# Expert weights through four landing buffers, copied into a ring of twelve by ScalarE

## The chip, the core and the metric

The kernel runs on one core of one Trainium2 chip. The metric is the device time of one execution in microseconds (us). Five engines run their own instruction streams and meet at semaphores: TensorE (PE; its weight loads are PEld), VectorE (DVE), ScalarE (ACT), GpSimd (POOL) and SyncE (SP), which here only issues DMAs.

## The reference, cut to what matters

Two transformer blocks over 512 tokens of width 1024, all in fp32. The first block mixes tokens, attends to a memory and ends in a mixture of 32 experts, four per token; the second has two kinds of attention and a gated feed-forward. The change touches the experts:

```
logits = hf @ w_router + b_router;  top_v, top_i = top_k(logits, 4);  top_w = softmax(top_v)
for each expert e, for the tokens xb that chose it:
    gu   = xb @ w_gate_up[e] + b_gate_up[e]          # w_gate_up[e]: 1024 x 2048, 8 MB
    gate = min(gu[:, :1024], 7); up = clip(gu[:, 1024:], -7, 7)
    out  = ((up + 1) * gate * sigmoid(1.702 * gate)) @ w_down[e] + b_down[e]   # w_down[e]: 4 MB
    y[token] += top_w * out
```

The 32 experts' weights are 384 MB, and all of them pass through the core once.

## The kernel before

The program has three stretches: dense layers (0 to about 398 us), the experts (about 398 to 1427 us), and the second block.

**Chunks and the ring.** Each expert is 12 chunks of 1 MB (`CW` = 2048 fp32 on each of 128 partitions): 8 of gate and up, 4 of down. I number the chunks 0 to 383 in the order in which SP loads them and TensorE uses them. Expert 0's gate/up is 0 to 7. Then come turns of twelve: turn i uses chunks 12i+8 to 12i+15 (gate/up of expert i+1) and 12i+16 to 12i+19 (down of expert i). Turn 30 ends with chunk 379, and chunks 380 to 383 (down of expert 31) close the stage. The ring `m_slot` has `RING` = 12 slots. SP's `moe_loads` waits until TensorE has used chunk c-12 (`m_used`) and then loads chunk c into the slot that this frees. TensorE waits for the load itself (`m_raw`).

**The other engines' turn.** Every engine works through its own list in order. In turn i:

- ACT (`moe_scalar`): evacuates the bias of expert i+1 (`bias_evacuate`), applies Silu to expert i+1 (`gate(i+1)`, which DVE awaits as `m_glu`), and, when TensorE has finished the down chunks of expert i, scales and evacuates its output (`y_evacuate`, to `ye`).
- POOL: gathers the tokens of expert i+2 (`xg`) once DVE has their indices, then scatter-adds the rows of expert i (`ye` into `x_rows`).
- DVE: selects slots for expert i+2; computes its indices (`indices`), which waits until the scatter of expert i-1 has landed; `swiglu(i+1)`, whose last step waits for `m_glu`; `pick_row(i+2)`; transposes the gathered tokens (`x_transpose(i+2)`, `xe`); transposes the activations (`act_transpose(i+1)`, `act_t`).
- TensorE: `gate_up_open(i+1)` at the head of turn i waits for `m_pick` and `m_x` of expert i+1, which DVE gave in the turn before.

**Memory.** While the experts run, the dense layers' buffers are idle: `raw` (3 slots of 8 KB per partition) and the split copies `hi` and `lo` (3 each) hold ring slots 0 to 8, and `xt_hi` the other three. The tiles `x` and `hbuf` and part of `xt_lo` are not used by the ring.

## Time and profile before

| | us |
|---|---|
| median of 3 runs | 2147.17 (2146.16 to 2148.36) |
| the profiled execution | 2146.05 |
| its span, first to last instruction | 2144.1 |
| PE, DVE, ACT busy in it | 2080.9, 859.6, 456.3 |
| granted TensorE clock, mean | 0.997 of full |

The profiled execution lasts 1.95 us longer than its span and is 1.1 us below the median. A busy PE says little by itself here, because queued matmuls count as busy; what TensorE waits for is read from the chain of waits and from the periods of its turns.

### The profile page before, as it was taken

Reading aid. Unit: us, or ns where it says so; the run is one execution under the profiler, and the core shown is the slowest. Engines: PE = TensorE matmul, PEld = TensorE weight load, DVE = VectorE, ACT = ScalarE, POOL = GpSimd, SP = SyncE. Lnnn points to the kernel's source line nnn. Section 1 sums busy time; section 2 is a strip of 40 time slices with the busy share of each in tenths; the row PEclk is TensorE's granted clock in tenths of the full one; section 3 lists DMA queues with packets and bytes.
Section 4 is the critical chain, followed back from the end, with each engine's and each line's share of the span. In section 5 each row is a group of like instructions: output and inputs, shape, how many; then the busy total and the mean of one; then the engine's idle time right before and its main releaser. Section 6 shows DMA issues by size and latency. Waiting matters only on the chain.

```text
span 2144.1 us, 42111 instructions
## 1 busy us (share of the span) xinstructions
PE 2080.9 (97%) x17518; PEld 1246.5 (58%) x17518; DVE 859.6 (40%) x1467; ACT 456.3 (21%) x740; POOL 356.3 (17%) x389
## 2 busy tenths in 40 slices
PE   6999999999999999999999999999999999999998
PEld 5888767333443443443343333347776777888887
DVE  4454434533323333333332332323566443544544
ACT  4252433000000000000000000024444522212211
POOL 1010001122322223222222222221201200000000
PEclk9999999999999999999999999999999999999999
DMA  6334112999999999999999999983111021332230
GB/s 238 108 119 146 59 40 83 415 407 402 409 407 403 405 410 405 402 410 403 400 408 398 405 408 393 400 280 120 59 60 40 1 79 59 98 98 98 86 110 39
DMA packets 157313, 520.50 MB, mean 243 GB/s; under 512 B 16412, under 2 KB 71760, under 8 KB 124400
## 3 DMA queue, kind: packets, MB, share of 16 engines
q1 hardware_dynamic: 136480, 494.96, 58.9%
q0 software_dynamic: 20784, 24.85, 4.8%
q8 instruction: 36, 0.59, 0.1%
q14 instruction: 13, 0.11, 0.0%
HBM read 509.61 MB, written 18.88 MB: 246 GB/s over the span
## 4 chain that ended last, share of the span: by engine, by line
PE 79%; SPq 8%; DMA 6%; DVE 3%; ACT 2%; issue 1%; POOL 1%; DVEq 0%; ACTq 0%; POOLq 0%
PE ps L2034 23%; PE ps L392 12%; PE ps L393 12%; PE ps L394 12%; PE ps L2048 11%; SPq L567 4%; SPq L569 3%; DMA ring_a<-in_w_down 3%; DMA ring_a<-in_w_gate_up 2%; PE ps L1908 1%; PE ps L1963 1%; PE ps L494 1%; PE ps L1918 1%; POOL rstd L466 1%; PE ps L1750 1%
## 5 line engine op out<-in xcount | busy, mean ns | idle before, releaser
L2034 PE MATMUL ps<-ring_a,xe 128*32 128x512 f32 x3912 | 432.7, 592 | 2.0 <-DMA ring_a<-in_w_gate_up 2.0
L2048 PE MATMUL ps<-ring_a,act_t 128*32 128x256 f32 x6000 | 333.6, 379 | 5.1 <-DMA ring_a<-in_w_down 3.7
L2034 PEld LDWEIGHTS ps<-ring_a,xe 128*32 128x32 f32 x3912 | 124.1, 110 | 284.1 <-issue 250.9
L2048 PEld LDWEIGHTS ps<-ring_a,act_t 128*32 128x32 f32 x6000 | 192.2, 110 | 154.0 <-issue 20.7
L2034 PE MATMUL ps<-ring_b,xe 128*32 128x512 f32 x2232 | 251.5, 594 | 0.0
L392 PE MATMUL ps<-xt_hi,hi 128*128 128x512 f32 x576 | 227.0, 394 | 2.1 <-DVE xt_lo L507 1.3
L394 PE MATMUL ps<-xt_hi,lo 128*128 128x512 f32 x576 | 224.8, 390 | 0.0
L393 PE MATMUL ps<-xt_lo,hi 128*128 128x512 f32 x576 | 224.7, 390 | 0.0
L1089 ACT ACTIVATE glu<-glu 128x768 f32<-128x768 f32 x32 | 27.0, 843 | 647.8 <-DVE glu L1604 647.8
L759 POOL DMA_INDIRECT x_rows<-ye,idx x96 | 152.7, 1590 | 37.9 <-issue 37.9
L2034 PEld LDWEIGHTS ps<-ring_b,xe 128*32 128x32 f32 x2232 | 68.6, 110 | 149.7 <-issue 143.1
L392 PE MATMUL ps<-hi,xt_hi 128*128 128x512 f32 (+1 forms) x384 | 145.8, 380 | 8.3 <-DVE lo L379 5.2
L394 PE MATMUL ps<-hi,xt_lo 128*128 128x512 f32 (+1 forms) x384 | 143.5, 374 | 0.0
L393 PE MATMUL ps<-lo,xt_hi 128*128 128x512 f32 (+1 forms) x384 | 143.4, 374 | 0.0
L1572 DVE COPY idx<-idx 128x3 int32<-128x3 int32 x33 | 5.6, 169 | 337.1 <-DMA x_rows<-ye,idx 328.0
L379 DVE TENSOR_TENSOR lo<-raw,hi 128x2048 fp32r<-128x2048 f32 x45 | 103.6, 2308 | 90.5 <-ACT hi L372 83.4
L743 POOL TENSOR_TENSOR held_x<-minus_half 128x1 f32<-128x1 f32 x65 | 12.6, 194 | 715.5 <-ACT ye L1095 370.8
L392 PEld LDWEIGHTS ps<-xt_hi,hi 128*128 128x128 f32 x576 | 108.6, 189 | 27.0 <-DVE xt_lo L507 3.0
L393 PEld LDWEIGHTS ps<-xt_lo,hi 128*128 128x128 f32 x576 | 108.6, 189 | 22.5 <-issue 0.5
L394 PEld LDWEIGHTS ps<-xt_hi,lo 128*128 128x128 f32 x576 | 108.4, 188 | 22.8
L751 POOL DMA_INDIRECT xg<-h_rows,idx x99 | 103.7, 1047 | 38.9 <-issue 38.9
L372 ACT ACTIVATE hi<-raw 128x2048 fp32r<-128x2048 f32 x45 | 85.7, 1911 | 103.3 <-PE ps L394 103.3
(299 smaller groups left out, 2461.4 us busy)
## 6 DMA issues: line engine op xcount, KB each, us to landing
ring_a<-in_w_gate_up SPq DMA_DIRECT2D x163, 1024.0 KB, 21.7
ring_a<-in_w_down SPq DMA_DIRECT2D x125, 1024.0 KB, 23.4
ring_b<-in_w_gate_up SPq DMA_DIRECT2D x93, 1024.0 KB, 19.2
raw<-in_w_in SPq DMA_DIRECT2D x20, 1024.0 KB, 7.5
raw<-in_w_gate SPq DMA_DIRECT2D x11, 1024.0 KB, 5.3
raw<-in_w_up SPq DMA_DIRECT2D x11, 1024.0 KB, 5.3
raw<-in_w_down SPq DMA_DIRECT2D x11, 1024.0 KB, 4.8
raw<-in_w_out SPq DMA_DIRECT2D x8, 1024.0 KB, 5.0
```

The costliest lines, as they stand in the source:

```text
L372: act.activation(hi[:, c % HL, :], raw[:, c % RAW, :], ACT.Copy).then_inc(S.hi_ready, 1)
L379: dve.tensor_tensor(lo[:, c % HL, :], raw[:, c % RAW, :], hi[:, c % HL, :].bitcast(F32), ALU.subtract).then_inc(S.lo_ready, 1)
L392: pe.matmul(dst_, l_hi, r_hi, start=first, stop=False)
L393: pe.matmul(dst_, l_hi, r_lo, start=False, stop=False)
L394: return pe.matmul(dst_, l_lo, r_hi, start=False, stop=last)
L567: sp.dma_start(m_slot(slot), src.squeeze(0) if len(src.shape) == 3 else src).then_inc(m_raw[slot], 16)
L569: sp.dma_start(m_slot(slot).rearrange("p (k n) -> p k n", k=2), src).then_inc(m_raw[slot], 16)
L751: pool.indirect_dma_start(xg[:, g, :], None, h_dram, bass.IndirectOffsetOnAxis(ap=idx[0][:, g:g + 1].bitcast(U32), axis=0), bounds_check=S ...
L759: pool.indirect_dma_start(x_dram, bass.IndirectOffsetOnAxis(ap=rows[:, g:g + 1].bitcast(U32), axis=0), ye[:, g, :], None, bounds_check=SEQ ...
L1089: act.activation(glu[:, :, :], glu[:, :, :], ACT.Silu, scale=ALPHA).then_inc(m_glu, 1)
L2034: last = pe.matmul(ps[QUAD * j:QUAD * j + QUAD, g, :], xe[:, g, QUAD * k:QUAD * k + QUAD], w[:, j, :, :, :], start=k == 0, stop=k == KT - 1)
L2048: last = pe.matmul(y_block(g, j, bank), act_t[:, g, QUAD * (2 * c + h):QUAD * (2 * c + h) + QUAD], w[:, h, QF * j:QF * j + QF], start=c == ...
```

## The change

- `LAND` = 4 buffers of one chunk each are laid over idle memory: the tile `x` (two), part of `xt_lo`, and `hbuf`.
- Chunks 0 to 11 go straight into their ring slots as before. Chunks 0 to 2 are issued as soon as `raw` is free and 3 to 6 as soon as TensorE has done with the `hi`/`lo` slots that they take, ahead of the stores of `h_rows` and `x_rows`; to allow that, ring slots 3 to 8 are assigned in another order (`early_slots`, `late_slots`).
- From chunk 12 on, SP loads chunk c into landing buffer c % 4 once ACT has copied chunk c-4 out of it (`m_ready`). ACT copies chunk c (`into_slot`) when it has landed and TensorE has used chunk c-12. TensorE waits for `m_ready`.
- In ACT's list, the eight copies of chunks 12i+20 to 12i+27 stand between the bias and `gate(i+1)` of turn i, and the four of chunks 12i+28 to 12i+31 between `gate(i+1)` and `y_evacuate` of expert i.
- A semaphore between two DVE instructions (`lam_r`) gives way to DVE's own step counter.

```diff
 RAW, HL = 3, 3
-RING = 12
+RING, LAND = 12, 4
 SPAN = SEQ + P
...
         ring_b = at("ring_b", HT, [P, RING - 9, CW])
+        land = [at(f"land{i}", o * KB, [P, CW]) for i, o in enumerate((72, 80, HT // KB + 24, 120))]
...
         m_raw = [sem(f"m_chunk_loaded{i}") for i in range(RING)]
-        m_used = sem("m_chunk_used")
+        m_used, m_ready = sem("m_chunk_used"), sem("m_chunk_in_slot")
         m_sel, m_pos, m_idx, m_pick = sem("m_sel"), sem("m_slot_sum"), sem("m_idx"), sem("m_pick")
...
+            sp.wait_ge(SA.lo_ready, SA.n)
+            for q in range(RAW):
+                moe_load(sp, 0, q, q)
+            for q in range(RAW, RAW + 4):
+                sp.wait_ge(SA.group_done, SA.first[SA.n - HL + 1 + (q - RAW) // 2])
+                moe_load(sp, 0, q, q)
             for t in range(T):
...
                 sp.dma_start(x_tile_rows(t), x[:, t, :]).then_inc(x_set, 16)
-            sp.wait_ge(SA.lo_ready, SA.n)
             moe_loads(sp)
...
+        split_slots = [RAW + i * HL + c % HL for c in range(SA.n - HL, SA.n) for i in range(2)]
+        early_slots, late_slots = list(range(RAW)) + split_slots[0:4], split_slots[4:6]
         def m_slot(s):
-            return ring_a[:, s, :] if s < 9 else ring_b[:, s - 9, :]
-        def moe_load(sp, e, j, q):
-            slot = q % RING
+            return ring_a[:, (early_slots + late_slots)[s], :] if s < 9 else ring_b[:, s - 9, :]
+        def moe_load(sp, e, j, q, landing=None):
+            slot = q if landing is None else q % LAND
+            to = m_slot(q) if landing is None else land[slot][:, :]
             src = moe_src(e, j)
             if j < KT:
-                sp.dma_start(m_slot(slot), src.squeeze(0) if len(src.shape) == 3 else src).then_inc(m_raw[slot], 16)
+                sp.dma_start(to, src.squeeze(0) if len(src.shape) == 3 else src).then_inc(m_raw[slot], 16)
             else:
-                sp.dma_start(m_slot(slot).rearrange("p (k n) -> p k n", k=2), src).then_inc(m_raw[slot], 16)
+                sp.dma_start(to.rearrange("p (k n) -> p k n", k=2), src).then_inc(m_raw[slot], 16)
...
         def moe_loads(sp):
-            for q in range(RAW):
-                moe_load(sp, 0, q, q)
             sp.wait_ge(SA.group_done, SA.first[SA.n])
-            for q in range(RAW, 9):
+            for q in range(RAW + 4, 9):
                 moe_load(sp, q // KT, q % KT, q)
...
             n2 = sp.value_load(n_blk[0:1, 1:2], min_val=NE - 2, max_val=MAXB - 2)
+            sp.wait_ge(x_set, 16 * T)
+            for k in range(LAND):
+                sp.wait_ge(m_raw[k], 16)
             with sp.Fori(0, n2) as i:
...
                 for q in range(RING):
-                    sp.wait_ge(m_used, i * 12 + (q + 1))
+                    sp.wait_ge(m_ready, i * 12 + (q + 1))
                     if q < 4:
-                        moe_load(sp, e_next, q + 4, q)
+                        moe_load(sp, e_next, q + 4, q, land)
                     elif q < 8:
-                        moe_load(sp, e_now, q + 4, q)
+                        moe_load(sp, e_now, q + 4, q, land)
                     else:
-                        moe_load(sp, e_after, q - 8, q)
+                        moe_load(sp, e_after, q - 8, q, land)
             for q in range(RING):
-                sp.wait_ge(m_used, n2 * 12 + (q + 1))
+                sp.wait_ge(m_ready, n2 * 12 + (q + 1))
                 if q < 4:
-                    moe_load(sp, NE - 1, q + 4, q)
+                    moe_load(sp, NE - 1, q + 4, q, land)
                 else:
-                    moe_load(sp, NE - 2 if q < 8 else NE - 1, KT + q % 4, q)
+                    moe_load(sp, NE - 2 if q < 8 else NE - 1, KT + q % 4, q, land)
...
             n1 = act.value_load(n_blk[0:1, 0:1], min_val=NE - 1, max_val=MAXB - 1)
+            n2 = act.value_load(n_blk[0:1, 1:2], min_val=NE - 2, max_val=MAXB - 2)
+            def into_slot(i, q):
+                act.wait_ge(m_raw[q % LAND], i * 48 + 16 * (q // LAND + 2))
+                act.wait_ge(m_used, i * 12 + (q + 1))
+                act.activation(m_slot(q % RING), land[q % LAND][:, :], ACT.Copy).then_inc(m_ready, 1)
...
             act.activation(tiny[:, 61:62], minus_half[:, 0:1], ACT.Copy).then_inc(m_y, 1)
-            act.wait_ge(r_wt, 1)
-            act.activation(wT[:, :], ps[0:NE, 5, :], ACT.Copy).then_inc(r_wt_sb, 1)
+            for q in range(KT, RING):
+                act.wait_ge(m_raw[q], 16)
+                act.activation(tiny[:, 48 + q - KT:49 + q - KT], minus_half[:, 0:1], ACT.Copy).then_inc(m_ready, 1)
             bias_evacuate(0)
+            for q in range(KT):
+                if q == 3:
+                    act.wait_ge(r_wt, 1)
+                    act.activation(wT[:, :], ps[0:NE, 5, :], ACT.Copy).then_inc(r_wt_sb, 1)
+                into_slot(0, q)
             gate(0)
-            with act.Fori(0, n1) as i:
+            with act.Fori(0, n2) as i:
...
                 bias_evacuate(i + 1)
-                gate(i + 1)
+                for q in range(KT, KT + RING):
+                    if q == 2 * KT:
+                        gate(i + 1)
+                    into_slot(i, q)
                 act.wait_ge(m_used, i * 12 + 20)
                 y_evacuate(i * 48 + 16, i + 3, slot_w)
+            bias_evacuate(n2 + 1)
+            for q in range(KT, RING):
+                into_slot(n2, q)
+            gate(n2 + 1)
+            act.wait_ge(m_used, n2 * 12 + 20)
+            y_evacuate(n2 * 48 + 16, n2 + 3, slot_w)
             act.wait_ge(m_used, n1 * 12 + 12)
...
-            def gate_up_chunk(k, q, landed):
-                pe.wait_ge(m_raw[q % RING], landed)
+            def gate_up_chunk(k, q, ready=None):
+                if ready is None:
+                    pe.wait_ge(m_raw[q], 16)
+                else:
+                    pe.wait_ge(m_ready, ready)
                 w = columns(m_slot(q % RING))
...
-            def down_chunk(c, q, landed, bank=3):
-                pe.wait_ge(m_raw[q % RING], landed)
+            def down_chunk(c, q, ready, bank=3):
+                pe.wait_ge(m_ready, ready)
                 w = m_slot(q % RING).rearrange("p (k n) -> p k n", k=2)
...
             for j in range(KT):
-                gate_up_chunk(j, j, 16)
+                gate_up_chunk(j, j)
                 if j == 1:
...
                 for j in range(KT):
-                    gate_up_chunk(j, 8 + j, i * 16 + (16 if j < 4 else 32))
+                    gate_up_chunk(j, 8 + j, i * 12 + (j + 1))
                     if j == 2:
...
                 for c in range(4):
-                    down_chunk(c, 16 + c, i * 16 + 32)
+                    down_chunk(c, 16 + c, i * 12 + (9 + c))
             pe.wait_ge(m_at, n1 + 1)
             for c in range(4):
-                down_chunk(c, 8 + c, n1 * 16 + 16, 5)
+                down_chunk(c, 8 + c, n1 * 12 + (c + 1), 5)
             pe.wait_ge(rel_dma, 32)
...
```

Three places show what each engine now has in its list. First SP, from the last load of the dense layers to the start of the expert loop (`a_lo_ready`: DVE has split a dense chunk; `a_group_done`: TensorE has used one; `route_logitsT`: the router's logits). Before:

```order
L363 DMA raw<-in_w_o 128x4x512 [waits a_lo_ready] x4
L530 DMA h_rows<-hbuf 128x1024 [waits norm_rows] x4
L534 DMA x_rows<-x 128x1024 [waits a_bank_evacuated0]
L534 DMA x_rows<-x 128x1024 [waits a_bank_evacuated1]
L534 DMA x_rows<-x 128x1024 [waits a_bank_evacuated2]
L534 DMA x_rows<-x 128x1024 [waits a_bank_evacuated3]
L567 DMA ring_a<-in_w_gate_up 128x2048 [waits a_lo_ready]
L567 DMA ring_a<-in_w_gate_up 128x2048 x2
L567 DMA ring_a<-in_w_gate_up 128x2048 [waits a_group_done]
L567 DMA ring_a<-in_w_gate_up 128x2048 x5
L567 DMA ring_b<-in_w_gate_up 128x2048 [waits route_logitsT]
L567 DMA ring_b<-in_w_gate_up 128x2048 x2
```

The same place now:

```order
L364 DMA raw<-in_w_o 128x4x512 [waits a_lo_ready] x4
L578 DMA ring_a<-in_w_gate_up 128x2048 [waits a_lo_ready]
L578 DMA ring_a<-in_w_gate_up 128x2048 x2
L578 DMA ring_a<-in_w_gate_up 128x2048 [waits a_group_done] x4
L538 DMA h_rows<-hbuf 128x1024 [waits norm_rows] x4
L542 DMA x_rows<-x 128x1024 [waits a_bank_evacuated0]
L542 DMA x_rows<-x 128x1024 [waits a_bank_evacuated1]
L542 DMA x_rows<-x 128x1024 [waits a_bank_evacuated2]
L542 DMA x_rows<-x 128x1024 [waits a_bank_evacuated3]
L578 DMA ring_a<-in_w_gate_up 128x2048 [waits a_group_done]
L578 DMA ring_a<-in_w_gate_up 128x2048
```

Seven of the first nine chunks moved ahead of the eight stores; two stayed behind them.

Second ACT, the whole of one turn of the expert loop before (`m_chunk_used` is TensorE's count of used chunks, `m_scattered` and `m_idx` the scatter and the indices):

```order
L1081 ISA [waits m_bias]
L1082 ACTIVATE bias_b<-ps 128x256 [waits m_bias_added]
L1083 ACTIVATE bias_b<-ps 128x256
L1088 REGISTER_ALU
L1089 ACTIVATE glu<-glu 128x768 [waits m_bias_added]
L1108 ISA
L1092 ISA [waits m_chunk_used]
L1093 REGISTER_ALU [waits m_scattered]
L1095 ACTIVATE ye<-ps,slot_w 128x256 [waits m_idx]
L1095 ACTIVATE ye<-ps,slot_w 128x256 x2
```

And the middle of that turn now, from the last two of the eight copies ahead of the Silu to the second of the four behind it (`m_chunk_loaded0` to `3` are the landing buffers' loads):

```order
L1094 REGISTER_ALU [waits m_chunk_loaded2]
L1095 ACTIVATE ring_a<-land_132 128x2048 [waits m_chunk_used]
L1094 REGISTER_ALU [waits m_chunk_loaded3]
L1095 ACTIVATE ring_a<-land_133 128x2048 [waits m_chunk_used]
L1107 REGISTER_ALU
L1108 ACTIVATE glu<-glu 128x768 [waits m_bias_added]
L1093 REGISTER_ALU
L1094 REGISTER_ALU [waits m_chunk_loaded0]
L1095 ACTIVATE ring_a<-land_130 128x2048 [waits m_chunk_used]
L1094 REGISTER_ALU [waits m_chunk_loaded1]
L1095 ACTIVATE ring_a<-land_131 128x2048 [waits m_chunk_used]
```

Between the bias and the Silu, and between the Silu and `ye`, there now stand copies, each with a wait for a load.

Third DVE, whose list in the expert loop is the same before and now; this is its second half of a turn in the kernel before (`m_glu` is ACT's Silu, `m_gathered` POOL's gather):

```order
L1604 TENSOR_TENSOR glu<-ps,bias_b 128x768 [waits m_bias_sb,m_chunk_used]
L1605 SCALAR_TENSOR_TENSOR up_82<-ps,bias_b 128x768
L1607 ISA
L1608 TENSOR_SCALAR up_82<-up_82 128x768 [waits m_bias_added]
L1542 REGISTER_ALU
L1611 SCALAR_TENSOR_TENSOR act_e<-glu,up_82 128x768 [waits m_glu,m_act_transposed,moe_dve_step]
L1582 REGISTER_ALU
L1583 ISA [waits m_chunk_used]
L1583 TENSOR_SCALAR pick<-const 96x32
L1594 ISA
L1597 STREAM_TRANSPOSE xe<-xg 128x768 [waits m_chunk_used,m_gathered]
```

Nothing moved here: `pick` and `xe`, which TensorE awaits before its next turn, stand behind the step that waits for ACT's Silu.

## Rows read from the trace of the kernel before

**Rows 1.** Page, parts 1 and 2: engines busy, DMA in 40 slices.

```profile
PE 2080.9 (97%) x17518; PEld 1246.5 (58%) x17518; DVE 859.6 (40%) x1467; ACT 456.3 (21%) x740; POOL 356.3 (17%) x389
...
DMA  6334112999999999999999999983111021332230
GB/s 238 108 119 146 59 40 83 415 407 402 409 407 403 405 410 405 402 410 403 400 408 398 405 408 393 400 280 120 59 60 40 1 79 59 98 98 98 86 110 39
```

**Rows 2.** Busy time by stretch: PE, PEld, DVE, ACT, POOL, clock, DMA share, GB/s.

```profile
700.00:800.00 100.00, 100.00 (x1270) 41.34 (x1266) 34.28 (x79) 7.78 (x18) 24.90 (x24) 1.00 1.03 407
...
1300.00:1400.00 100.00, 97.49 (x1182) 37.01 (x1182) 31.79 (x77) 7.78 (x18) 24.88 (x24) 1.00 1.02 399
```

**Rows 3.** Chain that ended last, 930 to 1070 us: start, duration, what.

```profile
961.62 7.73 PE ps L2034 x72
...
993.26 7.73 PE ps L2034 x72
...
1048.79 2.69 SPq L569
```

**Rows 4.** The same chain, 340 to 1480 us.

```profile
1153.92 7.73 PE ps L2034 x72
...
1350.95 7.73 PE ps L2034 x72
```

**Rows 5.** Single loads, each in its own stretch: chunks 26, 68, 367, 383.

```profile
L567 SPq DMA_DIRECT2D ring_a<-in_w_gate_up x1: 332/332/332, 442.6 to 442.6; - x1
...
DMA to landing us min/median/max: 6.8/6.8/6.8
...
L567 SPq DMA_DIRECT2D ring_a<-in_w_gate_up x1: 346/346/346, 553.2 to 553.2; - x1
...
DMA to landing us min/median/max: 11.5/11.5/11.5
...
L569 SPq DMA_DIRECT2D ring_a<-in_w_down x1: 372/372/372, 1354.6 to 1354.6; - x1
...
DMA to landing us min/median/max: 25.4/25.4/25.4
...
L569 SPq DMA_DIRECT2D ring_b<-in_w_down x1: 406/406/406, 1403.5 to 1403.5; - x1
...
DMA to landing us min/median/max: 18.8/18.8/18.8
```

**Rows 6.** The stage's end in order of time, from 1416 us.

```profile
1416.42 2.80 PE L2048 MATMUL ps<-ring_a,act_t 128*32 128x256 f32 x48 [1.18 <-DVE act_t L1591]
...
1426.92 1.02 PE L2084 MATMUL ps<-oh_b,rel_w 32*4 32x512 f32 x2
1427.63 1.20 ACT L1095 ACTIVATE ye<-ps,slot_s 128x256 f32<-128x256 f32 x3 [10.97 <-DMA x_rows<-ye,idx]
```

**Rows 7.** SP in order of time, 300 to 440 us: start, duration.

```profile
357.95 9.38 SPq L530 DMA_DIRECT2D h_rows<-hbuf  x4
...
371.67 7.16 SPq L567 DMA_DIRECT2D ring_a<-in_w_gate_up  x9
```

**Rows 8.** DVE in order of time, 290 to 340 us: last dense split.

```profile
330.39 2.29 DVE L379 TENSOR_TENSOR lo<-raw,hi 128x2048 fp32r<-128x2048 f32 x1 [9.91 <-ACT hi L372]
```

**Rows 9.** Page, part 6: issues, KB each, median us to landing.

```profile
raw<-in_w_out SPq DMA_DIRECT2D x8, 1024.0 KB, 5.0
```

**Rows 10.** ACT groups by line: count, busy us, mean ns, idle before.

```profile
L372 ACT ACTIVATE hi<-raw 128x2048 fp32r<-128x2048 f32 x45 | 85.7, 1911 | 103.3 <-PE ps L394 103.3
```

**Rows 11.** ACT and DVE in order of time, one turn from 582 us.

```profile
582.03 1.20 ACT L1095 ACTIVATE ye<-ps,slot_w 128x256 f32<-128x256 f32 x3 [8.68 <-PE ps L2048]
...
604.14 0.84 ACT L1089 ACTIVATE glu<-glu 128x768 f32<-128x768 f32 x1 [20.36 <-DVE glu L1604]
...
597.93 0.17 DVE L1572 COPY idx<-idx 128x3 int32<-128x3 int32 x1 [10.72 <-DMA x_rows<-ye,idx]
...
608.68 0.98 DVE L1597 STREAM_TRANSPOSE xe<-xg 128x768 f32<-128x768 f32 x1 [1.98 <-DMA xg<-h_rows,idx]
```

More of the change, by code:

```diff
@@ L335, in program @@
             ("bias", "squares", "variance", "rstd", "x"))
-        rel_dma, rel_flip, rel_f, rel_fs, lam_s, lam_e, lam_r = (sem(f"rel_{s}") for s in
-            ("dma", "turned", "f", "f_sb", "lambda_sums", "lambda_exp", "lambda"))
+        rel_dma, rel_flip, rel_f, rel_fs, lam_s, lam_e = (sem(f"rel_{s}") for s in
+            ("dma", "turned", "f", "f_sb", "lambda_sums", "lambda_exp"))
         hn_sq, hn_ss, hn_var, hn_rstd = (sem(f"head_norm_{s}") for s in ("squares", "sums", "variance", "rstd"))
@@ L1291, in vector_program @@
             link(dve.tensor_tensor(tiny[:, 44:45], tiny[:, 43:44], tiny[:, 42:43], ALU.subtract))
-            dve.tensor_scalar(tiny[:, 45:46], tiny[:, 44:45], LAMBDA_INIT, None, ALU.subtract).then_inc(lam_r, 1)
+            link(dve.tensor_scalar(tiny[:, 45:46], tiny[:, 44:45], LAMBDA_INIT, None, ALU.subtract))
             dve.wait_ge(m_scat, n1 * 48 + 64)
@@ L1364, in scale_heads @@
                                   ALU.mult).then_inc(y_n, 1)
-            dve.wait_ge(lam_r, 1)
             diff_logits(0)
```

## The prediction

> **What bounds the kernel now.** I read the page first. TensorE is busy 97% of the span, but it shares that with something else: in slices 9 to 26 the 16 DMA engines are busy 90% or more and move 393 to 415 GB/s [rows 1]. Two stretches of the expert stage tell the two apart. Between 700 and 800 us TensorE has no idle time and DMA share is 1.03; between 1300 and 1400 us DMA is as full (1.02) and TensorE is idle 2.5 us [rows 2]. Then the chain of waits. Early in the stage a turn of 12 chunks takes 993.26 - 961.62 = 31.64 us, 2.64 us a chunk, and the chain holds TensorE alone. At 1048.8 us SP's DMA issues enter the chain for good [rows 3], and from then on six turns take 1350.95 - 1153.92 = 197.0 us, 32.84 each [rows 4]. So the stage has two speeds: TensorE's, 31.64 us a turn, and one set by the loads.
>
> Single loads show when the second began. Chunk 68 is issued at 553.2 us and lands 11.5 later, at 564.7; chunk 367 at 1354.6 + 25.4 = 1380.0 [rows 5]. That is 815.3 us for 299 chunks, 2.727 us a chunk, 32.72 a turn, already while TensorE was still running at 31.64. The loads are therefore the slower stream from about 450 us on, and TensorE lived on its lead. I call lead the time from a chunk's landing to the end of its use. Chunk 26 was issued 0.2 us after TensorE had left chunk 14 in the same slot, and landed 6.8 us later, at 449.4 [rows 5]; with 12 slots its lead is 12 x 2.637 - 0.2 - 6.8 = 24.6 us. It drains by 32.72 - 31.64 = 1.08 us a turn, and needs some 20 turns to reach the 2.9 us that a chunk at least has (its own 2.6 and the handover). Turn 1 and 20 more is turn 21; the chain shows the first wait in turn 19, which agrees. At the end, chunk 383 lands at 1403.5 + 18.8 = 1422.3, and TensorE has left it when its next instruction starts at 1426.92 [rows 5, 6].
>
> **The early chunks and the four buffers.** The loads can gain only by starting earlier or by running without pause; the bytes stay the same. Now nine chunks are issued from 371.67 us, behind the stores that begin at 357.95 [rows 7]. The last dense split ends at 330.39 + 2.29 = 332.7 [rows 8], so seven chunks, 7 x 2.6 = 18 us of transfer, can run from there while the DMA engines have little to do. But a lead can't be larger than the buffers hold. With 12 slots and 4 landing buffers it becomes 16 x 2.637 = 42.2, minus the copy and two handovers (1.9 + 0.4), minus issue to landing. That last one is 6.8 us for chunk 26, which still queued behind another, and 5.0 us for a 1 MB load of the dense layers with nothing ahead of it [rows 9]. The lead is 33.1 to 34.9, so the loads run 8.5 to 10.3 us ahead of where they ran. I take 9.2: lead 33.8. Chunk 367 then lands at 1380.0 - 9.2 = 1370.8.
>
> **The copies.** 372 copies of 128x2048 on ACT. The same shape, rounding to fp32r instead of plain, takes 1.911 us [rows 10]; I bound the plain copy by 1.6 and 2.3. A turn has 12: 22.9 us, beside the Silu 0.84, the output's evacuation 1.2 and the bias, some 0.8: about 26 us of 32.7. It would need 2.5 us a copy for ACT to become the bound, so by amount of work the copies cost nothing: they lie beside TensorE. Their place costs. ACT takes its list in order, and what stood in it behind cheap waits now stands behind landings.
>
> - *Silu.* `gate(i+1)` follows the copy of chunk 12i+27. DVE's `swiglu(i+1)` waits for it, `pick_row(i+2)` and `x_transpose(i+2)` stand behind that in DVE's list, and TensorE's next head, ahead of chunk 12i+20, waits for both. So chunk 12i+27 must have landed before TensorE may begin chunk 12i+20: copy 2.1 with its handover, Silu 0.84, then some 2.2 of DVE and 0.5 of handovers, plus the 21.3 us until chunk 12i+27 is used. Lead demanded: about 27 us.
> - *Scatter and gather.* `y_evacuate` of expert i-1 follows the copy of chunk 12i+19. Behind it come the scatter, DVE's indices, which wait until the scatter has landed, the gather, and `xe` for the next head. Before the change this chain starts at the turn's head, and from `ye` at 582.03 to the end of `xe` at 608.68 + 0.98 takes 27.6 us, out of 31.64 [rows 11]. Now it starts 2.1 us after chunk 12i+19 has landed, or after TensorE's head, whichever is later. With 0.2 for the head's own handover the lead demanded is 2.1 + 27.6 + 0.2 = 29.9 us.
>
> The second is the harder one. While the lead is 33.8 neither waits: `ye` starts some 2 us later than now and the chain still ends within the turn (2.1 + 27.6 = 29.7 < 31.6). But the lead drains by 1.08 us a turn as before, and 33.8 - 29.9 = 3.9 us are gone in four turns. From about turn 5 on TensorE stops at the head of every turn, 1.1 us each, and follows the loads with 29.9 us between instead of 2.9. During the stage this costs no throughput, since the loads set the pace anyway. It is paid at the end, where TensorE still has 16 chunks to do that could have been done.
>
> **The sum.** The head of turn 30 is 1370.8 + 29.9 = 1400.7. The turn takes 31.6: 1432.3. The last four chunks wait for `act_t` as now, 1.2, and take 1426.92 - 1416.42 = 10.5 [rows 6]: 1444.0 against 1426.92, which is +17.1 us. The lead's bounds give +16.0 to +17.8; the copy's own bounds add -0.3 and +0.4, and a chain of 28.5 instead of 27.6 (a scatter delayed by fuller queues) 0.9 more. Behind the stage everything moves along: the last `ye` at 1427.63 waits for a scatter and for TensorE [rows 6], and both come later by about the same. The DVE semaphore that is dropped is nothing: two neighbours on one engine. The profiled execution would go from 2146.05 to 2163.2, and the median, 1.1 above it, to 2164.
>
> **Two rules against the rows.** What counts most here is whether the loads' pace changes. The rows have a DMA share of 1.03 and 1.02 and 407 and 399 GB/s in two stretches [rows 2], one with few loads under way and one with many (11.5 us to landing for chunk 68, 25.4 for chunk 367 [rows 5]): depth bought nothing. The Trainium skill, SBUF — State Buffer, Terms, says that DMAs reach the memory by other ports than the engines and can't collide with them; by it, landing away from the slots that TensorE reads gains nothing, and the sum stays +17.
> The Trainium skill, DMA: Bandwidth & Descriptors, Rules for kernel authors, says to issue a DMA early and wait on its semaphore late. By that rule the change should gain, as the first rival below has it; the rows on ACT's place in the chain are why I give it little.
>
> **Rivals.**
>
> - *The lead is worth what it was meant for* (faster). If no chain demanded 29.9 us, the end would be the last landing, 1422.3 - 9.2 = 1413.1, plus copy 2.1 and 4.6: 1419.8; or, if the loads ran at TensorE's pace, about 1417. That is -7 to -10 us, 2137 to 2140. It needs the chain of waits to be 4 us shorter than at 582 us and more, or the loads 3% faster: at 2.64 us a chunk or better the lead never falls. For it: the loads are only 3% too slow, so little decides. Against: their pace was even over 299 chunks. Chance 0.10.
> - *Four loads in flight are too few* (slower by far). After a landing three loads are left, at 407 GB/s [rows 2] 2.58 us each, 7.7 us of work. ACT needs up to 2.0 for `ye` and the bias and 1.9 for the copy, SP 0.5, and a new load some 2.4 until it moves data (5.0 less 2.6): 6.8. If it is over 7.7 once or twice a turn, the DMA engines run dry; each microsecond a turn is 30 us. For +0.5 a turn: 17 + 15, 2179. Against: chunk 68, with some four loads under way, ran at full pace. Chance 0.17.
> - *Little change.* The demanded lead is below what I read, and the drain takes most of the stage to reach it: within some 4 us of now. Chance 0.05.
> - The forecast, 2160 to 2169 by the bounds: 0.68.
>
> **The numbers.** 2164 is the likeliest. The range of 2150 to 2180 holds the forecast, the first half of the starved case and what lies just below, some 0.8; the faster rival stays out. This kernel's measurement can't tell 0.2% (4.3 us) from no change. Faster by more: 0.11; within it: 0.05; slower: 0.84.
>
> **What would show it.** In the changed profile: seven loads issued between 333 and 355 us; copies near 1.9 us; turns of 31.6 us at first and of 32.7 from about turn 5; TensorE's idle time in front of the head's bias matmul or the first matmul of a turn, ended by DVE's `xe`, in place of DMA landings; `ye` 2 us behind the head and later; the stage's end near 1444. The prediction is wrong if the turns stay at 31.6 (a faster kernel), if landings come 33 us or more apart per turn (the starved case), or if TensorE's waits are ended by ACT's copies.

## The result, and the profile after

The changed kernel takes 2169.07 us (median of 4 runs, 2162.3 to 2170.72) against 2147.14: ratio 1.0099, 95% interval 1.0087 to 1.0111. The prediction was 2164. Its profiled execution took 2168.29 us, with a span of 2166.3 us against 2144.1, which is +22.2.

First the windows that answer to [rows 2] (start:end, length, busy us of each engine, granted clock, DMA share, GB/s):

```profile
700.00:800.00 100.00, 99.11 (x1190) 53.70 (x1186) 32.20 (x79) 76.58 (x55) 24.86 (x24) 1.00 1.02 399
1300.00:1400.00 100.00, 99.45 (x1201) 52.15 (x1196) 32.15 (x76) 76.34 (x56) 25.40 (x24) 1.00 1.03 401
```

The DMA engines are as full as before and ACT is busy 76 us in 100. TensorE looks hardly worse: 0.9 us idle in 100 at 700 us. But weight loads (PEld) are busy 53.7 us. The two stretches read alike, so the fast first speed is gone. The early part of SP's list (answers to [rows 7]) and ACT's copies (the group beside [rows 10]):

```profile
332.00 18.23 SPq L578 DMA_DIRECT2D ring_a<-in_w_gate_up  x7
...
371.32 2.74 SPq L578 DMA_DIRECT2D ring_a<-in_w_gate_up  x2
...
385.79 6.25 SPq L578 DMA_DIRECT2D land<-in_w_gate_up  x4
```

```profile
L1095 ACT ACTIVATE ring_a<-land 128x2048 f32<-128x2048 f32 x279 | 534.0, 1914 | 178.1 <-PE ps L2084 69.6
...
L1095 ACT ACTIVATE ring_b<-land 128x2048 f32<-128x2048 f32 x93 | 177.8, 1911 | 56.5 <-PE ps L2070 54.0
```

Seven loads go out between 332 and 350 us, and a copy takes 1.91 us, both as predicted. The copies wait mostly for TensorE to leave the slot (181 us in all) and less for the load (48 us). Now one turn of TensorE, in order of time, from a head (the bias matmul, L2056) to the next:

```profile
747.65 0.38 PE L2056 MATMUL ps<-bias_gu,pick 96*32 96x512 bf16 x1
...
759.02 10.48 PE L2070 MATMUL ps<-ring_a,xe 128*32 128x512 f32 x96
769.32 3.36 PE L2084 MATMUL ps<-ring_a,act_t 128*32 128x256 f32 x49
773.01 7.81 PE L2084 MATMUL ps<-ring_a,act_t 128*32 128x256 f32 x140 [0.33 <-issue]
780.56 0.38 PE L2056 MATMUL ps<-bias_gu,pick 96*32 96x512 bf16 x1
```

The turn takes 780.56 - 747.65 = 32.91 us, against 31.64 in [rows 3]. The first down load (L2084) comes 768.89 - 747.65 = 21.24 us behind the head, against 20.85 in an undisturbed turn of before: 0.4 us are lost there, right at the head, where the last down matmuls of the turn before still run behind the first bias matmul. The larger part, 0.9 us, is lost in the down chunks: a pause after some 49 matmuls. All engines there, in order of time:

```profile
768.65 1.08 POOL L763 DMA_INDIRECT xg<-h_rows,idx  x1 [0.64 <-issue]
768.89 0.13 PEld L2084 LDWEIGHTS ps<-ring_a,act_t 128*32 128x32 f32 x4 [0.30 <-issue]
...
769.71 1.91 ACT L1095 ACTIVATE ring_a<-land 128x2048 f32<-128x2048 f32 x1 [0.59 <-DMA land<-in_w_gate_up]
770.04 1.05 POOL L763 DMA_INDIRECT xg<-h_rows,idx  x1 [0.31 <-issue]
...
771.39 1.01 POOL L763 DMA_INDIRECT xg<-h_rows,idx  x1 [0.30 <-issue]
...
772.27 0.14 PEld L2084 LDWEIGHTS ps<-ring_a,act_t 128*32 128x32 f32 x2 [0.60 <-ACT ring_a L1095]
...
773.02 1.05 PEld L2084 LDWEIGHTS ps<-ring_a,act_t 128*32 128x32 f32 x23 [0.61 <-issue]
```

TensorE's weight loads stop twice, 0.6 us each. The profile puts the first stop down to an ACT copy, but that copy ended at 771.62 us, before the stop began (771.67), and the second to nothing ("issue"). Two things are new beside the down chunks: ACT's copies, and POOL's three gathers (L763), of which two are issued after the first down load. Before the change the same place of a turn reads:

```profile
759.52 1.05 POOL L751 DMA_INDIRECT xg<-h_rows,idx  x1 [0.31 <-issue]
...
760.63 0.13 PEld L2048 LDWEIGHTS ps<-ring_a,act_t 128*32 128x32 f32 x4 [0.30 <-issue]
760.88 1.01 POOL L751 DMA_INDIRECT xg<-h_rows,idx  x1 [0.30 <-issue]
761.06 6.23 PE L2048 MATMUL ps<-ring_a,act_t 128*32 128x256 f32 x112
```

Its last gather is issued 0.25 us behind the first down load, that of after 2.5 us behind. The stage's end answers to [rows 6]:

```profile
1434.51 2.80 PE L2084 MATMUL ps<-ring_a,act_t 128*32 128x256 f32 x48 [1.18 <-DVE act_t L1624]
...
1445.01 1.02 PE L2120 MATMUL ps<-oh_b,rel_w 32*4 32x512 f32 x2
1445.30 1.20 ACT L1114 ACTIVATE ye<-ps,slot_s 128x256 f32<-128x256 f32 x3 [10.54 <-PE ps L2084]
```

1445.0 against 1426.9: 18.1 of the 22.2 us are there by the stage's end. The other 4.1 come behind it, where TensorE's granted clock is lower than before. After:

```profile
1445.00:1500.00 55.00, 52.73 (x197) 33.66 (x194) 25.09 (x19) 27.41 (x36) 15.10 (x26) 0.97 0.45 148
...
1550.00:1600.00 50.00, 45.85 (x252) 36.67 (x250) 29.05 (x51) 23.55 (x57) 0.00 (x0) 0.93 0.19 64
2100.00:2166.00 66.00, 60.07 (x257) 48.95 (x255) 29.72 (x33) 8.72 (x7) 0.00 (x0) 0.97 0.12 48
```

Before, the same work:

```profile
1427.00:1482.00 55.00, 52.81 (x199) 33.31 (x199) 26.30 (x19) 27.52 (x36) 15.09 (x26) 1.00 0.46 151
...
1532.00:1582.00 50.00, 45.99 (x263) 37.59 (x264) 29.45 (x52) 23.84 (x61) 0.00 (x0) 0.97 0.20 64
2080.00:2144.00 64.00, 57.86 (x255) 47.27 (x253) 29.72 (x33) 8.72 (x7) 0.00 (x0) 1.00 0.13 49
```

Each of the three stretches has some 3 to 4 us more at the lower level (1.2 GHz, half of full) than before, which costs up to 1.6 to 2 us. The same DVE and ACT instructions lie 18.1 us later than before at the stage's end, and 1.3, 1.3 and 1.5 us more behind each of the three stretches. It varies from run to run: the run of 2162.3 us had a mean of 0.998, the other three 0.994. Why the chip granted less is not shown.

### The profile page after: what moved, and what is told of

Read it like the earlier page. It is cut to its first block, busy times and chain, and to the rows that moved or that the text cites. A ratio compares the mean times of both kernels' runs of the same rounds, so it can differ in the third digit from the quotient of the medians.

```text
span 2166.3 us, 43235 instructions
## 1 busy us (share of the span) xinstructions
PE 2104.5 (97%) x17518; PEld 1385.4 (64%) x17518; DVE 860.8 (40%) x1467; ACT 1157.0 (53%) x1116; POOL 358.4 (17%) x389
## 4 chain that ended last, share of the span: by engine, by line
PE 92%; DVE 3%; ACT 2%; POOL 1%; issue 1%; DMA 0%; DVEq 0%; ACTq 0%; POOLq 0%
PE ps L2070 31%; PE ps L2084 16%; PE ps L393 12%; PE ps L394 12%; PE ps L395 12%; PE ps L1941 1%; PE ps L1996 1%; PE ps L495 1%; POOL rstd L467 1%; PE ps L1951 1%; PE ps L1783 1%; PE ps L1933 1%; PE ps L1804 1%; DVE xt_lo L508 0%; PE ps L2044 0%
## 5 line engine op out<-in xcount | busy, mean ns | idle before, releaser
L1095 ACT ACTIVATE ring_a<-land 128x2048 f32<-128x2048 f32 x279 | 534.0, 1914 | 178.1 <-PE ps L2084 69.6
L2070 PE MATMUL ps<-ring_a,xe 128*32 128x512 f32 x3912 | 440.7, 592 | 0.0
L2084 PE MATMUL ps<-ring_a,act_t 128*32 128x256 f32 x6000 | 354.7, 379 | 5.9 <-DVE act_t L1624 1.2
L2084 PEld LDWEIGHTS ps<-ring_a,act_t 128*32 128x32 f32 x6000 | 274.2, 110 | 92.8 <-issue 45.8
L2070 PEld LDWEIGHTS ps<-ring_a,xe 128*32 128x32 f32 x3912 | 145.4, 110 | 264.4 <-issue 259.8
L2070 PE MATMUL ps<-ring_b,xe 128*32 128x512 f32 x2232 | 260.5, 593 | 0.0
L1095 ACT ACTIVATE ring_b<-land 128x2048 f32<-128x2048 f32 x93 | 177.8, 1911 | 56.5 <-PE ps L2070 54.0
L2070 PEld LDWEIGHTS ps<-ring_b,xe 128*32 128x32 f32 x2232 | 103.7, 110 | 116.2 <-issue 108.1
L755 POOL TENSOR_TENSOR held_x<-minus_half 128x1 f32<-128x1 f32 x65 | 12.3, 189 | 731.6 <-ACT ye L1114 386.5
```

The source lines that it names most:

```text
L1095: act.activation(m_slot(q % RING), land[q % LAND][:, :], ACT.Copy).then_inc(m_ready, 1)
L2070: last = pe.matmul(ps[QUAD * j:QUAD * j + QUAD, g, :], xe[:, g, QUAD * k:QUAD * k + QUAD], w[:, j, :, :, :], start=k == 0, stop=k == KT - 1)
L2084: last = pe.matmul(y_block(g, j, bank), act_t[:, g, QUAD * (2 * c + h):QUAD * (2 * c + h) + QUAD], w[:, h, QF * j:QF * j + QF], start=c == ...
```

## The experiments

For each kernel I add up what its turns lose. A turn runs from one bias matmul at a head to the next (as 747.65 to 780.56 above); from each I take off 31.63 us, the length of an undisturbed one, over turns 1 to 19 and 20 to 30 of the profiled execution. Here, and in the expectations, turns are counted from 1: turn n is the loop's turn n - 1, by which the chunks are numbered and the prediction counts. The turn shown above is turn 11. "End" is the first instruction behind the down chunks, as in [rows 6]. The stage's first head lies anywhere from 394.7 (e6) to 398.6 us (before), so 3.9 us of a difference of ends can come from ahead of the stage. The ratio is to the kernel before as measured beside each run (2146.7 to 2147.2 us).

| kernel | lost, turns 1-19 | 20-30 | end, us | time, us | ratio to before (95%) |
|---|---|---|---|---|---|
| before | 0.1 | 10.3 | 1426.9 | 2147.1 | |
| after | 18.8 | 11.1 | 1445.0 | 2169.1 | 1.0099 (1.0087-1.0111) |
| e1 evacuation first | 20.2 | 12.6 | 1448.6 | 2166.0 | 1.0083 (1.0066-1.0099) |
| e2 before, gather 2 us later | 20.8 | 12.5 | 1448.8 | 2169.2 | 1.0105 (1.0088-1.0122) |
| e3 early loads alone | 1.9 | 8.8 | 1425.7 | 2146.7 | 0.9999 (0.9990-1.0009) |
| e4 landing alone | 30.7 | 11.4 | 1456.9 | 2178.9 | 1.0150 (1.0133-1.0167) |
| e5 before, gather early | 0.1 | 10.4 | 1426.2 | 2146.7 | 0.9995 (0.9985-1.0004) |
| e6 after, gather early | 12.9 | 12.9 | 1438.6 | 2161.2 | 1.0065 (1.0051-1.0078) |
| e7 e2 without rows | 24.9 | 14.9 | 1453.7 | 2175.9 | one run |
| e8 seven landing turns | 0.1 | 5.4 | 1420.9 | 2142.2 | 0.9975 (0.9966-0.9984) |
| e9 e6, Silu sooner | 9.8 | 12.3 | 1437.5 | 2157.7 | 1.0052 (1.0036-1.0067) |
| e10 ten landing turns | 1.8 | 5.1 | 1422.3 | 2143.1 | 0.9977 (0.9968-0.9987) |
| e11 gather 0.8 us later | 12.6 | 5.9 | 1430.7 | 2151.7 | 1.0026 (1.0016-1.0035) |
| e12 products behind | 1.9 | 9.5 | 1424.0 | 2146.6 | 0.9999 (0.9989-1.0009) |

**e1: evacuation ahead of the last copy.**

```
                for q in range(KT, KT + RING):
...
+                    if q == KT + RING - 1:
+                        act.wait_ge(m_used, i * 12 + 20)
+                        y_evacuate(i * 48 + 16, i + 3, slot_w)
                     into_slot(i, q)
-                act.wait_ge(m_used, i * 12 + 20)
-                y_evacuate(i * 48 + 16, i + 3, slot_w)
```

> The changed kernel with one edit: in ACT's list the evacuation of the down products (y_evacuate) stands ahead of the copy of chunk 12i+31 instead of behind it. Theory A: TensorE's loss of 0.7 to 1.4 us in each turn falls where POOL issues the gather of the next rows beside the down chunks; the gather is late there because the evacuation is 2.1 us late, behind a copy. With the evacuation first the gather begins 2 us earlier (between -2.6 and -0.2 us of the first down load, as before the change), the pauses of TensorE's weight loads in the down chunks go, turns are 31.6 to 31.8 us, the stage ends at 1412 to 1418 us and the time is 2136 to 2144. Theory B: it is the copies themselves, or the waits and register computations that TensorE now has for every down chunk, that cost it; both stay, so the pauses stay and the time is 2165 to 2170.

The gathers hardly moved: the turn that begins its down chunks at 737.55 us has its last gather at 739.73, still 2.2 us behind. ACT now waits for loads ahead of the evacuation. Its 2166.0 us are theory B's forecast and 22 us above theory A's, but this did not separate the theories, since the edit missed what theory A needed.

**e2, e11, e12: the gather late, in the kernel before.** The loop stands ahead of the gathers; in e11 it runs four times, in e12 seven of the eight products stand behind the gathers.

```
             pool.wait_ge(m_x, n)
-            hold(pool, k)
+            for j in range(LATE):          # LATE = 8
+                hold(pool, k + j)
             for g in range(GROUPS):
                 pool.indirect_dma_start(xg[:, g, :], None, h_dram, ...
```

> The kernel before with one edit: ahead of each gather POOL does its one-column product (189 ns) eight times instead of once, so each gather is issued about 2 us later; loads, ring, ACT and TensorE's waits are those of before. Theory A (a gather that is issued beside the down chunks costs TensorE 0.7 us a pause): gathers end near +3.5 us of the first down load, turns 3 to 20 go from 31.63 to 32.3 to 33 us, with pauses in the down chunks that no load explains; the loads then keep up, so the late turns lose nothing more: 2158 to 2168. Theory B (copies or TensorE's own waits): no pause appears, 2146 to 2150.

> The kernel before with POOL's product four times ahead of each gather instead of eight: each gather about 0.8 us later than before, not 2 us. If TensorE pauses only for gathers that are issued beside the down chunks, half of the turns get one pause of 0.7 us or a shorter one, some none: turns of 31.63 to 32.4 us, 2147 to 2160. If the loss does not depend on where the gather falls (the products themselves, or any delay), it is already that of eight products: 2165 to 2170.

> A control for the late gathers: the kernel before, with the seven further products of POOL behind each gather instead of ahead of it. POOL does the same work beside the down chunks, but each gather is issued when it was before. If it is the time of the gather's issue that makes TensorE pause, nothing changes: turns of 31.63 us until the loads run out, 2145 to 2149. If it is POOL's products, or POOL being busy at all beside the down chunks, the pauses are there as with the late gathers: 2160 to 2170.

e2 has no landing buffer and no copy, and costs what the whole change costs (1 us more than the 2158 to 2168 expected). One turn of it, in order of time:

```profile
770.28 0.13 PEld L2050 LDWEIGHTS ps<-ring_a,act_t 128*32 128x32 f32 x4 [0.30 <-issue]
...
770.83 1.08 POOL L753 DMA_INDIRECT xg<-h_rows,idx  x1 [0.64 <-issue]
...
772.22 1.05 POOL L753 DMA_INDIRECT xg<-h_rows,idx  x1 [0.31 <-issue]
...
773.57 1.01 POOL L753 DMA_INDIRECT xg<-h_rows,idx  x1 [0.30 <-issue]
...
774.33 0.15 PEld L2050 LDWEIGHTS ps<-ring_a,act_t 128*32 128x32 f32 x3 [0.56 <-issue]
...
775.05 1.92 PEld L2050 LDWEIGHTS ps<-ring_a,act_t 128*32 128x32 f32 x40 [0.57 <-issue]
```

The same two pauses. With e11's 0.8 us most turns have one. With e12 POOL is as busy as in e2 (the fifth pair of numbers, 29.12 us in 100 of e2 and 29.05 of e12), and TensorE's weight loads (the second pair) are back at 41 us:

```profile
700.00:800.00 100.00, 99.59 (x1190) 50.36 (x1186) 32.47 (x80) 7.78 (x18) 29.12 (x45) 1.00 1.02 398
...
700.00:800.00 100.00, 100.00 (x1274) 41.38 (x1270) 32.86 (x78) 7.81 (x18) 29.05 (x45) 1.00 1.03 406
```

e12's time is that of before; 1.9 us are lost in its early turns (two of them have one pause, with the last gather begun 1.5 and 1.3 us behind the first down load), and the loads' waits later are shorter by about half of that. So it is when the gather is issued that counts, and not that POOL is busy.

**e7: the late gather with nothing to move.**

```
-... IndirectOffsetOnAxis(ap=idx[0][:, g:g + 1] ...
+... IndirectOffsetOnAxis(ap=idx_far[:, g:g + 1] ...   # every index 8 * SEQ, out of bounds
```

> The kernel before with late gathers (POOL's product eight times ahead of each) in which every index of the gather points beyond the table, so that POOL issues the same three instructions but no row is moved (the gathered rows are left out: xg keeps its zeros; scatter and all else stay). If the pauses come from what POOL issues, they stay: turns of about 32.7 us and 2165 to 2171. If they come from the moving of the 384 rows by the DMA engines, they go: turns of 31.63 us at first, 2145 to 2150.

```profile
774.13 1.01 POOL L754 DMA_INDIRECT xg<-h_rows,idx_far  x1 [0.30 <-issue]
```

```profile
774.18 0.16 PEld L2052 LDWEIGHTS ps<-ring_a,act_t 128*32 128x32 f32 x4 [0.47 <-issue]
774.93 0.14 PEld L2052 LDWEIGHTS ps<-ring_a,act_t 128*32 128x32 f32 x3 [0.59 <-issue]
775.67 1.43 PEld L2052 LDWEIGHTS ps<-ring_a,act_t 128*32 128x32 f32 x29 [0.60 <-issue]
```

This kernel leaves out the gathered rows. The pauses stay, three here, and turns 6 and 20, whose last gathers happen to begin 0.4 us ahead of and 0.4 us behind the first down load, have none. So the pauses don't come with the rows' data, but with what is left of a gather: what POOL does to issue it, which takes it as long as before, or the small DMA packets that it still makes. Those are as many as in e2, with a third less data. The queue of POOL in e2 and in e7 (packets, MB, share of the DMA engines):

```profile
q0 software_dynamic: 20784, 24.85, 4.8%
...
q0 software_dynamic: 20784, 16.49, 3.9%
```

No run tells these two apart. The 2175.9 us of this single run lie above the 2165 to 2171 expected and above e2; most of its turns have three pauses where e2 mostly has two, and why is not shown. The Trainium skill, Perfetto Trace Analysis, DMA Instruction — SWDGE (GPSIMD), says that such an instruction's time in a profile is the writing of its descriptors and not the transfer; 1.01 us with and without rows agrees.

**e5, e6: the gather early.** DVE writes the rows to gather into a tile of their own before it waits for the scatter. e5 is the kernel before with this, e6 the changed one. POOL gathers by the new tile, and ACT's evacuation waits for the shift (`m_shift`) instead of `m_idx`.

```
                 dve.wait_ge(m_pos, n + 1)
-                if scattered is not None:
-                    dve.wait_ge(m_scat, scattered)
                 if gathered is not None:
                     dve.wait_ge(m_gathered, gathered)
+                link(dve.tensor_scalar(row_f[:, :], ps[:, 6, 0:GROUPS], 4.0, ...))
+                dve.tensor_scalar(idx_g[:, :], row_f[:, :], 4.0 * CAP, ...).then_inc(m_idx, 1)
+                if scattered is not None:
+                    dve.wait_ge(m_scat, scattered)
...
+                dve.wait_ge(m_idx, n + 1)
+                dve.tensor_copy(idx[0][:, :], idx_g[:, :]).then_inc(m_shift, 1)
```

> The kernel before with the gather taken off the scatter: DVE writes the rows to gather into a tile of their own as soon as TensorE has summed the slots (third gate/up chunk), and only the shift of the older indices waits for the scatter's landing, so the gathers are issued some 14 to 9 us ahead of the first down load instead of 2 us ahead to 2 us behind it. Theory A (a gather costs TensorE only beside the down chunks): nothing changes, turns 31.63 us until the loads run out, 2145 to 2149. A rival (each gather costs TensorE wherever it falls, or the transposes move too): turns of 32.2 us or more from the start, 2160 and up.

> The changed kernel with the same edit of the gather; copies, landing buffers, early loads and the order of ACT's list stay as they are. Theory A: the pauses of TensorE in the down chunks go with the gathers, turns are 31.63 us, and the lead now lasts for nearly all of the stage: its end at 1412 to 1420 us and 2136 to 2144 in all. Theory B (copies, late evacuation, or the waits that TensorE has for each down chunk): the pauses stay, 2165 to 2171. The prediction's own mechanism (TensorE stops about 1.1 us at each head for xe, because the evacuation is late): removed too, since the gather no longer waits for the scatter, so the place of the time that comes back (down chunks or head) tells it from theory A.

e5: nothing changes; beside gate/up chunks the gathers are free. e6: turns 2 to 7 take 31.63 us each with twelve copies in every one. Turn 2, from head to head:

```profile
482.89 0.40 PE L2059 MATMUL ps<-bias_gu,pick 96*32 96x512 bf16 x4
...
514.53 0.40 PE L2059 MATMUL ps<-bias_gu,pick 96*32 96x512 bf16 x4
```

Only one turn, the 26th, has a pause in its down chunks, and there two gathers began 3.3 and 4.7 us behind the first down load. So the copies as such take nothing from TensorE. But only 8 us come back, and 2161.2 us are outside both forecasts (2136 to 2144, 2165 to 2171), since from turn 8 on it stops elsewhere. TensorE's waits from 440 to 1420 us (sum, times, longest):

```profile
PE ps L2073 <- DVE xe L1633: 12.7, 23, 0.6
PE ps L2059 <- DVE pick L1619: 5.0, 10, 0.8
```

These are the heads, and this is the kind of wait that I had predicted.

**e9: Silu one copy sooner, on top of e6** (`if q == 2 * KT:` became `2 * KT - 1`).

> The changed kernel with the gather taken off the scatter, and in ACT's list Silu one copy sooner, ahead of the copy of chunk 12i+27. If TensorE's stops at the heads there come from Silu standing behind a copy that waits for its load, two or three more turns of 31.63 us are won (the stops begin at turn 10 instead of 8) and the time is 2157 to 2160 against 2161. If they come from the pace of the four landing buffers (load and copy in a cycle), whatever Silu's place, it is 2160 to 2163 or more, since a later copy frees its buffer later.

The first stop moves from turn 8 to turn 10 and 3.5 us come back: Silu's place sets the lead that is demanded. New stops behind ACT's copies (5.8 us in nine) show that the later copy costs something too.

**e3, e4: each half alone.** e3 is the kernel before with the loads of chunks 0 to 6 issued where after issues them. e4 is after with them issued where before does.

> The kernel before with the seven early loads alone: no landing buffers, no copies, chunks go straight into twelve ring slots. If the lead of the loads is what it was read to be (24.6 us, drained at 1.08 us a turn), nine more microseconds of lead carry the turns of 31.63 us on for about eight more turns: stage end 1418 to 1420, time 2137 to 2141. If the early loads only pull the ring's first fill forward and the lead is limited by the twelve slots, no change: 2145 to 2148.

> The changed kernel without the early start: chunks 0 to 6 are issued where they were before, landing buffers and copies stay. Theory A: TensorE is held by its own pauses at about 32.6 us a turn from the second turn on, so the loads need no lead: 2166 to 2171, as with the seven early chunks. Were the early loads to pay even so, it would be 8 to 10 us slower than the changed kernel: 2177 to 2180.

e3: no change. The loads start sooner, find twelve slots full and wait. e4 is 10 us slower than after, and turn 1 alone takes 44.05 us. Its chain:

```profile
381.03 27.48 DMA ring_b<-in_w_gate_up
...
408.93 10.82 DMA land<-in_w_gate_up
419.77 1.92 ACT ring_a L1091
421.85 8.14 DMA land<-in_w_down
...
433.23 0.85 ACT glu L1104
```

The first Silu stands behind the copies of chunks 12 to 19, and those behind loads that start late. Neither branch of e4's expectation had this: the second had its time, for another reason.

**e8, e10: landing only while there is a lead to gain.** e6's gather, then landing buffers and copies for seven turns (ten, with e9's Silu, in e10); from there loads go straight into the ring and ACT's list is that of before.

```
+            for first, last, free, to in ((0, TURNS, m_ready, land), (TURNS, n2, m_used, None)):
...
+                with sp.Fori(first, last) as i:
...
-                    sp.wait_ge(m_ready, i * 12 + (q + 1))
+                        sp.wait_ge(free, i * 12 + (q + 1))
...
+            with act.Fori(TURNS, n1) as i:
+
+                bias_evacuate(i + 1)
+                gate(i + 1)
+                act.wait_ge(m_used, i * 12 + 20)
+                y_evacuate(i * 48 + 16, i + 3, slot_w)
```

> The landing buffers and copies for the first seven turns alone (chunks 12 to 95), with the early loads and with the gather taken off the scatter; from chunk 96 on, loads go straight into the ring and ACT's list is that of before. Theory (the lead is drained by 1.08 us a turn wherever TensorE runs at 31.63 us; the copies only hurt once Silu and the gather stand behind copies that wait for loads): the first seven turns take 31.63 us, the direct ring then goes on with a lead near that of before, so the turns of 32.7 us begin some six to eight turns later than before the change: stage end 1417 to 1421 us, 2137 to 2143 in all. A rival (twelve direct slots can't take over the lead, or the change of mode costs loads): turns of 32.7 us begin at turn 20 again or sooner, 2145 to 2155.

> As the kernel with landing buffers for the first turns alone, with two edits: ten such turns instead of seven, and in them Silu one copy sooner (ahead of the copy of chunk 12i+27), with which turns of 31.63 us lasted to the tenth. Theory (each turn for which buffers hold a load more than the ring could is worth 1.08 us, as long as nothing critical stands behind a waiting copy): the turns of 32 to 33 us begin at turn 28 or 29 instead of 26, the stage ends at 1417 to 1420 us and the time is 2138 to 2142. Rival (after seven turns the lead has sunk to what twelve direct slots hold, so more landing turns bring nothing): 2141 to 2144.

e8 is faster than both kernels, by 0.25% (0.16 to 0.34) against before: its first head to its stage's end takes 1023.5 us, against 1028.4. Turns of 31.63 us last to turn 25, and the last ones wait for loads:

```profile
PE ps L2093 <- DMA ring_a<-in_w_gate_up: 3.3, 7, 0.7
```

e10 brings nothing more, and its 2143.1 us are above the 2138 to 2142 of its theory: it lost 1.6 us in its turns 9 to 11, and the late waits are as large.

## Why the prediction was right in sum and wrong in a step

- *The copies* (1.911 us each, hidden by amount of work): as forecast, 1914 and 1911 ns. That TensorE runs beside them at full pace is shown by e6's turns 2 to 7.
- *The early loads* (333 to 355 us): as forecast, 332.0 to 350.2. That the buffers carry the extra lead is supported by e3 against e8; e8 also has the gather early, which by itself (e5) is worth nothing.
- *The failed step* is "While the lead is 33.8 neither waits". I had seen that the evacuation, scatter, indices and gather would all run 2.1 us late, and costed that at nothing because the chain still ended within the turn. It moved the gather beside the down chunks, where it stops TensorE's weight loads by 0.6 to 0.7 us at a time. The forecast was turns of 31.6 us to about the loop's turn 5 (turn 6 here) and then 1.1 us lost at each head, waiting for `xe`; measured were 18.8 us lost in turns 1 to 19, some 1.0 a turn from turn 2 on. Of these, 13.2 are lost behind the first down load and 5.5 between a head and it; e2, without any copy, splits as 15.0 and 5.7, and in neither does TensorE wait for `xe` or `pick`. The place and the start were wrong, and the size per turn agreed by chance.
- *The heads' stops* for `xe` are real but second in line: they show once the gather is out of the way (e6), from turn 8 (the loop's 7) and not from the loop's 5. e6 frees the gather from the scatter, so what is left there is the Silu chain, for which I had said a lead of 27. (33.8 - 27) / 1.08 is 6.3 turns after the loop's turn 1, which is turn 2 here; turns 2 to 7 were free, and the first stop is in turn 8. e9 supports it: Silu one copy sooner moves that stop by two turns.
- *The stage's end*, 1444.0 forecast, 1445.0 measured, for another reason than I gave. In sum, 29.9 us lost with late gathers (18.8 + 11.1) take the place of the 10.4 us of load waits (0.1 + 10.3). That this came to what the forecast's other mechanism gave is luck.
- *"Behind the stage everything moves along"*: 4.1 us more, by the granted clock. That is most of the distance from 2164 to 2169.
- *The rivals.* Four loads in flight were not too few in steady state: DMA share stayed at 1.02 and 1.03. Without the early seven, e4 reached that rival's 2179, but by the losses of after and 10 us from the copies ahead of the first Silu. The lead could be cashed in, as the faster rival had it, but only with the gather early and landing ended in time: e8's stage ends at 1420.9 against its 1419.8.

## What to carry to other kernels

When an edit delays something off the critical path, look at where it lands: ask what the bottleneck engine is doing at its new place, not only whether the chain still ends in time. A deeper buffer helps a stream that is 3% too slow only by the lead that it can store, so it needs the early start and the room together (e3, the start alone, brings nothing; e4, the room alone, also has the late gathers, so what the room alone is worth stays open), and it can be dropped once the lead has sunk to what the plain ring holds (e8). A loss on TensorE in such a stage is free up to the waits for loads that it replaces (10.4 us here) and counts in full beyond: e11 loses 18.5 us in its turns, and its stage, 1430.7 - 394.9 = 1035.8 us against 1028.4, is 7.4 longer.

## What the runs showed of the hardware

- An indirect gather on POOL (1.0 us each, three in a row, 1.4 us apart) that begins late enough beside the down chunks makes TensorE's weight loads pause. The fourteen traces together give 354 turns (1 to 19 of the six in which TensorE later waits for loads, 1 to 30 of the others). In 171 of them the last gather begins less than 0.9 us behind the first down load, or ahead of it: none has a pause. In 160 it begins more than 1.5 us behind: all but one have one to three pauses, each 0.35 to 0.74 us (mostly 0.7) from one weight load to the next, and more of them the later the gathers are. Between 0.9 and 1.5 us, 14 of 23 have one: before's turns 2 and 3 have none with 1.4 us, e11's turn 13 has one. Where exactly the edge lies stays open.
- Why it happens is not settled. A down chunk has 48 matmuls and 48 weight loads in 2.6 us, a gate/up chunk 24 and 24, so TensorE's instructions come twice as fast there. That fits a short stop in their supply which waiting instructions hide beside gate/up chunks and not beside down chunks, but it is argued and not shown; the trace shows only "issue", no run measured the supply, and none changed the rate of instructions alone. The Trainium skill, TensorE: Matmul & The Clock Gate, gives in its table at the head a queue of 64 instructions. By it the cover would be, as an estimate, 64 / 48 of a gate/up chunk, 3.5 us, and 64 / 96 of a down chunk, 1.7 us.
- After a pause TensorE's busy share hardly falls (99.1%), while the weight loads' rises from 41 to 54 us in 100: in such a kernel the length of a turn is the number to read, not the busy share.
